# Attention on VectorE: the low half of a transposed piece ahead of the reduction of a score row

**Trace summary.** The page is one execution under the profiler, slowest core; times in us unless marked ns, Lnnn a source line. Parts: engine busy times, 40 slices in busy tenths (PEclk is TensorE's granted clock), DMA queues, the critical chain, the costliest instruction groups (busy, mean ns, idle before and its releaser), DMA issues.

```text
span 1283.9 us, 18491 instructions
## 1 busy us (share of the span) xinstructions
PE 1227.0 (96%) x6468; PEld 1041.4 (81%) x6468; DVE 732.8 (57%) x1348; ACT 486.4 (38%) x942; POOL 393.3 (31%) x342
## 2 busy tenths in 40 slices
PE   7999999989999998999999999999999989999996
PEld 6998788878888886887888888888888778888885
DVE  4615392267877775675766556656556453333357
ACT  6513212357777773443423333333333222201212
POOL 0099131154555510001813233233233122202200
PEclk9999999999999998999999999999999999999998
DMA  9232342295655411223122122122121264330202
GB/s 353 67 99 82 133 120 96 99 313 112 148 147 146 94 23 66 83 79 134 60 88 88 61 98 96 51 98 98 49 98 65 82 262 164 132 131 14 118 33 99
DMA packets 48260, 140.57 MB, mean 109 GB/s; under 512 B 18454, under 2 KB 18502, under 8 KB 45500
## 3 DMA queue, kind: packets, MB, share of 16 engines
q1 hardware_dynamic: 42620, 122.10, 26.7%
q0 software_dynamic: 5296, 16.87, 6.9%
q10 hardware_dynamic: 288, 0.85, 0.2%
HBM read 103.53 MB, written 35.68 MB: 108 GB/s over the span
## 4 chain that ended last, share of the span: by engine, by line
PE 89%; DVE 3%; issue 3%; ACT 2%; DMA 1%; DVEq 0%; POOL 0%; SPq 0%; ACTq 0%
PE ps L2261 19%; PE ps L2241 9%; PE ps L2242 9%; PE ps L2240 9%; PE ps L2184 7%; PE ps L499 3%; PE ps L501 3%; PE ps L500 3%; PE ps L2093 3%; PE ps L1979 2%; PE ps L1978 2%; PE ps L1980 2%; PE ps L2077 2%; PE ps L2213 2%; PE ps L2215 2%
## 5 line engine op out<-in xcount | busy, mean ns | idle before, releaser
L1161 DVE TENSOR_TENSOR ev<-ps,ev 128x512 f32<-128x512 f32 x133 | 90.2, 690 | 116.1 <-PE ps L2242 116.1
L1161 DVE TENSOR_TENSOR z<-ps,z 128x512 f32<-128x512 f32 x80 | 51.6, 686 | 123.2 <-PE ps L2261 122.8
L2240 PE MATMUL ps<-t_hi,s_hi 128*128 128x512 f32 x304 | 118.3, 389 | 0.0
L2241 PE MATMUL ps<-t_lo,s_hi 128*128 128x512 f32 x304 | 118.3, 389 | 0.0
L2242 PE MATMUL ps<-t_hi,s_lo 128*128 128x512 f32 x304 | 118.3, 389 | 0.0
L1077 ACT ACTIVATE s_hi<-s_sum 128x512 fp32r<-128x512 f32 x72 | 45.6, 633 | 131.0 <-PE ps L2242 131.0
L1161 DVE TENSOR_TENSOR ptl<-ps,pth 128x512 fp32r<-128x512 f32 (+1 forms) x120 | 76.2, 636 | 30.8 <-ACT pth L971 28.4
L2240 PE MATMUL ps<-op_hi,s_hi 128*128 128x512 f32 x228 | 88.7, 389 | 0.0
L2241 PE MATMUL ps<-ol,s_hi 128*128 128x512 f32 x228 | 88.7, 389 | 0.0
L2242 PE MATMUL ps<-op_hi,s_lo 128*128 128x512 f32 x228 | 88.7, 389 | 0.0
L961 ACT ACTIVATE pr<-ps,nm 128x896 f32<-128x896 f32 (+3 forms) x96 | 71.2, 742 | 30.8 <-DVE nm L1429 29.9
(11 more groups left out here) (318 smaller groups left out, 3209.6 us busy)
## 6 DMA issues: line engine op xcount, KB each, us to landing
hid_scratch<-hf SPq DMA_DIRECT2D x22, 512.0 KB, 2.9
w_raw<-w_stream SPq DMA_DIRECT2D x18, 512.0 KB, 4.0
raw_b<-w_stream SPq DMA_DIRECT2D x18, 512.0 KB, 5.0
qk_scratch<-qk_hi SPq DMA_DIRECT2D x12, 512.0 KB, 2.6
qk_scratch<-qk_lo SPq DMA_DIRECT2D x12, 512.0 KB, 2.9
qa<-qk_scratch POOLq DMA_DIRECT2D x24, 256.0 KB, 4.3
ks<-qk_scratch POOLq DMA_DIRECT2D x24, 256.0 KB, 5.5
hb_raw<-hid_scratch SPq DMA_DIRECT2D x3, 2048.0 KB, 7.3
```

The source lines that it names most:

```text
L1161: return dve.tensor_tensor(out, a, b, op)
L2240: pe.matmul(out, s_hi[:, j, k], x_hi[:, k, :], start=k == 0, stop=False)
L2241: pe.matmul(out, s_hi[:, j, k], x_lo[:, k, :], start=False, stop=False)
```

**Timings so far.**

| what | value |
|---|---|
| median of three runs | 1286.44 us (1285.92 to 1292.03) |
| profiled execution | 1285.62 us, span 1283.9 us |
| TensorE busy | 1227.0 us (96%) |
| VectorE busy | 732.8 us (57%) |
| ScalarE busy | 486.4 us (38%) |
| GpSimd busy | 393.3 us (31%) |
| TensorE share of the chain that ended last | 89% |

**Task.**

```python
def dilated_window_branch(q, k, v, window, dilation):
    ...
    s = jnp.einsum('bnqrhd,bnkrhd->bnrhqk', qs, ks).astype(jnp.float32)
    ...
    m = jnp.max(s, axis=-1, keepdims=True)
    p = jnp.exp(s - m)
    den = jnp.sum(p, axis=-1, keepdims=True)
    o = jnp.einsum('bnrhqk,bnkrhd->bnqrhd', (p / den).astype(v.dtype), vs)
...
def forgetting_attention(q, k, v, log_f):
    ...
        p = jax.nn.softmax(jnp.where(causal, s + bias, -jnp.inf), axis=-1)
        outs.append(jnp.einsum('bhqk,bkhd->bqhd', p.astype(v.dtype), v[:, :q1]))
```

**Modification.** In each step of a unit VectorE issues `pt_low` ahead of `row_max`; it was the other way round. The prologue ahead of the loop, and the orders of TensorE and ScalarE, stay as they are.

```diff
@@ -1463,10 +1463,10 @@
                 if prev:
                     sum_inverse(*prev)
                 for b in range(max(g + 1, 2)):
+                    if b < len(on) and on[b]:
+                        pt_low(*on[b])
                     if b < QB and ahead_:
                         row_max(*ahead_, b)
-                    if b < len(on) and on[b]:
-                        pt_low(*on[b])
                     if b == 1 and prev:
                         y_unit(*prev)
```

**Predicted.** The prediction took TensorE to bound attention before, a closed ScalarE-VectorE chain after. Its terms, 71+76+66+53+19+12-10+11, gave 298 us against some 202: plus 96, so 1382 us, range 1358 to 1402.

**Effect.** The kernel now needs 8.9% more time.

The changed kernel takes 1402.11 us (1401.31 to 1406.19) against 1286.86 us in the same comparison: ratio 1.0893, 95% interval 1.0857 to 1.0929, so 115 us more. The granted TensorE clock, averaged over the profiled execution, fell to 0.946.

What follows compares the result with a forecast made beforehand.

Steps and rivals of the forecast that it cites:

- TensorE sets the pace before: Attention before the change: TensorE is busy 182.68 of 200 us, ScalarE 148, VectorE 157; about 17 us per half body.
- closes a chain: Attention steps with both operations: high half, low half, row minimum, exponential follow one another over two engines without overlap.
- The sum: All of attention: the chain's terms together 298 us against some 202 before, so plus 96 us.
- the term for VectorE: Attention: row minima about 76 us, low halves 53, hand-overs 12, minus 10 for an overlap in the one-piece unit.
- The term for TensorE's own pieces on the chain: Attention: scores and transposes just behind an exponential, which no ScalarE work hides, by estimate plus 11 us.
- The clock: TensorE's new gaps in attention: its granted clock may fall from 1.00, making the time longer; no size given.
- The way to no loss: Attention: if high halves always came long before VectorE asks, time stays at 1286 us; within 0.5% was given 3%.

**Why the prediction was right.**

**The cause.** The exponential of a row waits for the row's minimum on VectorE. Once the low half stands ahead of that minimum, VectorE must first wait for ScalarE's copy of the high half; and that copy stands, in ScalarE's fixed order, behind the exponential of the row before. So ScalarE and VectorE take turns instead of working side by side. In the whole of attention VectorE's wait for high halves went from 28 to 156 us, and for at most 44 of these was ScalarE itself waiting for TensorE. With a stand-in of equal size at the same place the kernel took 1423.8 us while it waited for the high half and 1315.5 us when it did not, against 1284.9 us for the kernel before. That wait is worth 108 of 139 us (the clock that falls with it included, and also the wait for the transposes that ScalarE copies); the mere place of the operation ahead of the row minimum, together with a wait that the edit added, the other 31.

**TensorE sets the pace before, and two other engines after.** This held. The prediction said that no work is added and only its order closes a chain; the busy times of ScalarE's exponentials (71.1 us) and high halves (66.0 us) and of VectorE's low halves (76.4 us) are within 0.2 us of those of before, and a half body of the loop (four units) went from 16.9 to 27.2 us. In it TensorE was busy 19.7 us, so it idled 27% where the prediction said a third; part of its work ran at half the clock.

**The sum, and where it was off.** The prediction summed the chain to 298 us for attention against some 202, so 96 us more, and 1382 us; 1402.1 us was measured, at the very end of the range of 1358 to 1402. On ScalarE's own time after the change, the term for VectorE (low half, row minimum and hand-overs, less one overlap) had been set at 76 + 53 + 12 - 10 = 131 us; the trace has 122 us of waiting for row minima. The term for TensorE's own pieces on the chain had been set at 11 us; the trace has 44 us of waiting for transposes. That is the term that was mis-sized: by 33 us, of which 13 go away with the clock kept up. The other term was 9 us too long, so the errors partly cancel.

**The clock.** The prediction named a lower granted clock in TensorE's new gaps only as a way in which the sum could be too short, and put no microseconds on it. It did fall: at the two places per half body where TensorE waits for an exponential before a first piece (2.95 and 3.21 us without work in the trace), the grant goes to 0.50 (1.2 GHz of 2.4), and it stays there for about 3 us after one gap and 6 us after the other. In a half body it is 0.81 on average. The Trainium skill's page "TensorE: Matmul & The Clock Gate", Part 1, gives the same two levels, the lower for an idle TensorE, and the trace agrees. With these two gaps filled with transposes whose results nobody uses, the clock stayed at 1.00 and the kernel took 1381.4 us: 92 us over the kernel before, where the changed kernel loses 115. So some 21 to 23 us are the clock; the fill itself delays the real transposes by 0.65 us in one gap and 0.17 us in the other, so by estimate the clock may cost up to 10 us more (twelve half bodies). That the filled kernel meets the forecast of 1382 to a microsecond is partly luck, since even at full clock ScalarE waited 31 us for transposes and not 11, and 120 us for row minima and not 131.

**The way to no loss.** The prediction said the swap would be free if the high half always came long before VectorE asks. In the trace of before VectorE waited 28 us for high halves; after, 156 us. The high half comes late because it is made in the same step, behind an exponential.

**A linear count would have been wrong.** Swapping only in the first step of each unit costs 29.5 us, only in the second 37.3 us, both 115 us. Of the 48 us between the sum and 115, some 21 to 23 or more are the clock, which fell to 0.81 in attention only with both swapped. The likely reason for the rest, argued and not measured by itself, is ScalarE's slack behind TensorE (12.8 of 16.9 us busy in a half body before), which one closed step uses up and the other no longer finds.

**What to carry to other kernels.**

When two engines with fixed orders feed each other, write down both orders and look for a loop: if A's second result waits for B, and B's turn waits for A's first, exchanging two operations on B can turn parallel work into turns at no change in busy time. Put first the operation whose input is ready, and whose result another engine waits for; the other one, whose input is still being made, fills the time behind it. Where a change opens gaps on TensorE, add a term for its clock.

**What the runs showed of the hardware.**

VectorE's subtraction with both operands in SBUF took 1.35 us for 128x384 while GpSimd subtracted in SBUF too, and 0.55 us when GpSimd did not. With one operand in PSUM and one in SBUF, 128x384 took 0.56 us and 128x512 never over 0.70 us in the changed kernel, also where GpSimd's subtraction ran beside it (start, length, instruction):

```profile
411.91 2.35 POOL L1734 TENSOR_TENSOR wo_lo<-wo_raw,wo_hi  x1 [0.19 <-POOL wo_hi L1849]
...
413.03 0.69 DVE L1161 TENSOR_TENSOR ptl<-ps,pth 128x512 fp32r<-128x512 f32 x1 [1.65 <-ACT pth L971]
```

The Trainium skill's "GPSIMD Engine Reference", section 1 (Specifications), has the rule: GpSimd's SBUF interfaces are shared with VectorE, with contention where a VectorE instruction has two SBUF inputs; the runs agree, with 1.35 against 0.55 us for two SBUF inputs and 0.69 us for one. It matters for experiments: the operand that frees an instruction of a wait can bring a contention of its own.

Twenty-four transposes that computed nothing, in each of two gaps per half body, made the changed kernel 21 us shorter (1402.1 to 1381.4 us): they stood almost wholly where TensorE waited anyway, and the granted clock in the loop of attention stayed at 1.00 instead of 0.81.
